# Two cross-attentions in rounds of two jobs

**Trace summary.** One profiled execution on the slowest core, in us unless ns is written; L12 is line 12 of the kernel. 1 busy time (PEld: TensorE's weight loads), 2 busy tenths in 40 slices (PEclk: granted clock), 3 DMA queues, 4 the chain that ended last, 5 costly groups with the idle time before them and its releaser, 6 DMA issues.

```text
span 1430.7 us, 23660 instructions; the slowest of 8 cores (1417.9 to 1430.7 us)
## 1 busy us (share of the span) xinstructions
PE 1359.5 (95%) x9662; PEld 1296.2 (91%) x9662; DVE 497.7 (35%) x1329; ACT 435.3 (30%) x900; POOL 375.9 (26%) x172
## 2 busy tenths in 40 slices
PE   5999988999999999999999999999999999999997
PEld 5899986999997999999999999999998787899996
DVE  6655455352245361222211222222444433321211
ACT  7333333354233354322211222223333221221100
POOL 1212211347310347433333333334222000000000
PEclk9999998999999999999999999999999989899999
DMA  7311203226511227322222222222443045366774
GB/s 211 114 45 45 60 30 99 89 77 204 177 45 30 89 78 219 122 85 75 70 76 91 89 75 88 65 67 79 154 153 116 16 127 169 99 198 204 208 207 151
DMA packets 45448, 157.32 MB, mean 110 GB/s; under 512 B 5688, under 2 KB 9152, under 8 KB 43933
## 3 DMA queue, kind: packets, MB, share of 16 engines
q1 hardware_dynamic: 39100, 134.62, 30.9%
q10 hardware_dynamic: 6241, 21.20, 4.4%
HBM read 147.78 MB, written 8.05 MB: 109 GB/s over the span
## 4 chain that ended last, share of the span: by engine, by line
PE 76%; DVE 5%; DMA 2%; ACT 2%; issue 2%; POOL 1%; DVEq 0%; ACTq 0%
PE psum L959 67%; DMA w_raw<-in_w 2%; PE psum L1077 1%; PE psum L1033 1%; PE psum L1055 1%; PE psum L1016 1%; PE psum L1092 1%; PE psum L1044 1%; POOL w_lo L905 1%; PE psum L1143 1%; DVE p_att L1634 1%; PE psum L1128 0%; PE psum L1153 0%; DVE m_lo L1397 0%; DVE g_lo L1733 0%
## 5 line engine op out<-in xcount | busy, mean ns | idle before, releaser
L905 POOL TENSOR_TENSOR w_lo<-w_raw,w_hi 128x1024 fp32r<-128x1024 f32 (+1 forms) x162 | 375.0, 2318 | 736.5 <-ACT w_hi L1165 736.4
L959 PE MATMUL psum<-h_hi,w_hi 128*128 128x298 f32 (+3 forms) x1248 | 381.6, 306 | 2.7 <-DVE rs L1746 1.9
L959 PE MATMUL psum<-h_hi,w_lo 128*128 128x298 f32 (+3 forms) x1248 | 378.4, 303 | 0.0
L959 PE MATMUL psum<-h_lo,w_hi 128*128 128x298 f32 (+3 forms) x1248 | 378.0, 303 | 0.0
L959 PEld LDWEIGHTS psum<-h_hi,w_hi 128*128 128x128 f32 x1248 | 236.7, 190 | 4.4 <-DVE rs L1746 2.2
L959 PEld LDWEIGHTS psum<-h_hi,w_lo 128*128 128x128 f32 x1248 | 237.1, 190 | 0.6
L959 PEld LDWEIGHTS psum<-h_lo,w_hi 128*128 128x128 f32 x1248 | 236.9, 190 | 0.7
L1165 ACT ACTIVATE w_hi<-w_raw 128x1024 fp32r<-128x1024 f32 (+1 forms) x162 | 161.3, 998 | 158.3 <-PE psum L959 125.8
L959 PE MATMUL psum<-hq,w_raw 128*128 128x178 f32 x896 | 141.5, 317 | 4.9 <-DMA w_raw<-in_w 4.8
L959 PEld LDWEIGHTS psum<-hq,w_raw 128*128 128x128 f32 x896 | 137.3, 191 | 8.4 <-issue 4.1
L959 PE MATMUL psum<-hid_lo,w_hi 128*128 128x298 f32 x352 | 105.7, 300 | 0.0
(11 more groups left out here) (255 smaller groups left out, 1982.9 us busy)
## 6 DMA issues: line engine op xcount, KB each, us to landing
w_raw<-in_w SPq DMA_DIRECT2D x234, 512.0 KB, 3.9
xin<-in_x SPq DMA_DIRECT2D x8, 582.0 KB, 12.7
w_raw<-in_w SPq DMA_DIRECT2D x16, 192.0 KB, 2.4
w_raw<-in_w SPq DMA_DIRECT2D x8, 384.0 KB, 4.0
x<-in_x ACTq DMA_DIRECT2D x1, 2384.0 KB, 13.9
mem<-in_mem ACTq DMA_DIRECT2D x2, 1024.0 KB, 5.6
out_mk<-mk ACTq DMA_DIRECT2D x2, 1024.0 KB, 6.5
out_mv<-mv ACTq DMA_DIRECT2D x2, 1024.0 KB, 4.6
```

Of the source, the lines that this page charges most:

```text
L905: pool.tensor_tensor(buf["w_lo"][:, i % RING, 0:w], buf["w_raw"][:, n % RAW, 0:w], buf["w_hi"][:, i % RING, 0:w].bitcast(F32), ALU.subtrac ...
L959: mm = pe.matmul(out, buf[w][:, slot, c], x[:, kk, a:b], start=(kk == 0 and i == 0), stop=(kk == s.total - 1 and i == len(terms) - 1))
```

**Old kernel.**

| what | value |
|---|---|
| time, median of 3 executions | 1432.75 us |
| profiled execution | 1432.49 us |
| its span, slowest core (of 1417.9 to 1430.7) | 1430.7 us |
| TensorE matmul busy | 1359.5 us (95%) |
| VectorE / ScalarE / GpSimd busy | 497.7 / 435.3 / 375.9 us |
| chain that ended last: TensorE's share | 76% |
| mean granted TensorE clock, slowest core | 0.975 |
| cross-attention of layer 0 (first score to first matmul behind it) | 376.9 to 468.4 us |
| cross-attention of layer 1 | 1181.0 to 1229.1 us |

**Reference program.**

```python
def attend(q, k, v, mask):
    ...
    s = jnp.einsum("...qhgd,...khd->...hgqk", qg, k, preferred_element_type=jnp.float32) * (dh ** -0.5)
    s = jnp.where(mask[..., None, None, :, :], s, NEG_INF)
    lse = jax.nn.logsumexp(s, axis=-1)
    p = jnp.exp(s - lse[..., None]).astype(v.dtype)
    o = jnp.einsum("...hgqk,...khd->...qhgd", p, v).reshape(*lead, tq, h, dh)
    ...

def cross_attn(h, mk, mv, w_q, w_o):        # 4 heads of 256, memory of 256 rows, D = 1024
    bn, L, _ = h.shape
    q = (h @ w_q).reshape(bn, L, CA_HEADS, CA_HEAD_DIM)
    o, _ = attend(q, mk, mv, jnp.ones((L, mk.shape[1]), dtype=bool))
    return o.reshape(bn, L, -1) @ w_o

# in each layer l:
        mk, mv = memory_kv(mem_prompt, norm_mem[l], w_ca_kv[l])
        xp = xp + cross_attn(rms_norm(xp, norm_ca[l]), mk, mv, w_ca_q[l], w_ca_o[l])
        xs = xs + cross_attn(rms_norm(xs, norm_ca[l]), cache_mem_k[l], cache_mem_v[l], w_ca_q[l], w_ca_o[l])
```

**Patch.** Both cross-attentions are ordered by `paired_attention`, which the first and the third attention use already, in place of `attention`, which goes. The values of both jobs of a pair are one step, three rounds behind their scores, into two banks. The query units 2 to 7 stand in rounds 0, 1, 3, 4, 5, 6 of layer 0 (of 10 rounds with scores) and 0, 0, 1, 1, 2, 2 of layer 1 (of 4). The sample's scores come in round 8 and round 4.

```diff
+CA_ROUNDS, CA_ROUNDS_1 = (0, 1, 3, 4, 5, 6), (0, 0, 1, 1, 2, 2)
...
-        self.paired = kind in ("dense", "sparse", "dilated")
+        self.paired = kind != "sample"
...
-    def attention(self, jobs, fills, kind, l, sample_at):
-        n, made, sample, pairs = len(jobs), [], None, 0
-        for s in range(n + 3):
-            if s < n:
-                made.append(self.scores(**jobs[s]()))
-            if s == sample_at:
-                sample = self.sample_scores(kind, l)
-            if 1 <= s <= n:
-                self.normalise(made[s - 1])
-            if s == sample_at + 1:
-                self.normalise(sample)
-            for fill in fills.get(s, ()):
-                fill()
-            if s == sample_at - 1:
-                self.samples += 1
-                self.add("samprep", what=kind, l=l)
-            if 2 <= s <= n + 1:
-                made[s - 2].m = self.mix + (s >= 3)
-                self.transposes(made[s - 2])
-            if s >= sample_at + 2 and pairs < PAIRS:
-                self.sample_values(sample, pairs)
-                pairs += 1
-            if s >= 3:
-                self.values(made[s - 3])
-        for i in range(pairs, PAIRS):
-            self.sample_values(sample, i)
-        return self.add("Sout", what=kind, l=l, splits=[self.new_split()], draw=self.tiles, mixes=self.mix)
...
-            step = len(parts) * (n // 2 - 1) + (1 if n % 2 == 0 else min(3, len(parts) - 1))
-            fills.setdefault(step, []).append(fill)
-        out = sc.attention(jobs, fills, "ca", l, max(fills) + 1)
+            fills.setdefault((CA_ROUNDS if l == 0 else CA_ROUNDS_1)[n - 2], []).append(fill)
+        out = sc.paired_attention(jobs, fills, "ca", l, max(fills) + 2)
...
-            return bank(SECOND_MIX_BANK) if job.kind == "cross" and job.m % 2 else mix_bank
+            return bank(SECOND_MIX_BANK) if job.kind == "cross" and job.pt % 2 else mix_bank
...
-                out = job.m - 1 if job.kind == "cross" else job.m
+                out = job.m
                 if out > 0:
                     pe.wait_ge(sem["mixed_out"], out)
                 sums_read(s)
                 pt = arena("pt", job)
                 q, keys, heads = shape_of(job)
                 if job.kind == "cross":
-                    for c in range(2):
-                        for m in range(2):
-                            ch = P * (2 * job.h + c)
-                            mm = pe.matmul(mix_banks(job)[:, P * c:P * c + q], buf[f"mn{job.l}"][:, m, ch:ch + P],
-                                           pt[:, job.pt, P * m:P * m + q], start=(m == 0), stop=(m == 1))
+                    for job in s.jobs:
+                        for c in range(2):
+                            for m in range(2):
+                                ch = P * (2 * job.h + c)
+                                mm = pe.matmul(mix_banks(job)[:, P * c:P * c + job.q], buf[f"mn{job.l}"][:, m, ch:ch + P],
+                                               pt[:, job.pt, P * m:P * m + job.q], start=(m == 0), stop=(m == 1))
...
-                    for job in s.jobs if job.kind == "dense" else (job,):
+                    for job in s.jobs if job.kind in ("dense", "cross") else (job,):
                         op = copy(mix_place(job)(buf[mix_of(job)[0]]), mixed_values(job))
...
-                        for job in s.jobs if job.kind == "dense" else (job,):
+                        for job in s.jobs if job.kind in ("dense", "cross") else (job,):
                             place = mix_place(job)
                             op = dve.tensor_tensor(place(buf[lo]), mixed_values(job), place(buf[hi]).bitcast(F32), ALU.subtract)
                         op.then_inc(sem["mixed_out"], 1)
```

**Forecast.** TensorE was taken to bound the kernel at both cross-attentions; layer 0 +9 us, layer 1 +2 us and clock +1 us summed to +12 us. As some gaps may overlap others, 1442 us was likeliest, range 1431 to 1451 us.

**Outcome.** The edit cost 1.2% of the run time.

| what | before | changed |
|---|---|---|
| time, median (executions) | 1433.26 us (5) | 1454.7 us (5) |
| ratio, with its 95% interval | | 1.0119 (1.0068 to 1.0169) |
| profiled execution / its span | 1432.49 / 1430.7 us | 1452.54 / 1450.7 us |
| mean granted clock, slowest core | 0.975 | 0.974 |
| TensorE matmul busy, instructions | 1359.5 us, 9662 | 1359.5 us, 9662 |

A forecast was written before the change was run, and what follows sets the result against it.

The forecast's parts named there:

- the mechanism: Cross-attention rounds without a query unit: values wait for ScalarE's copy of the second transpose, made behind both exponentials, about 1.8 us.
- the waits in layer 0: Layer 0's cross-attention: gaps of about 1.8 us behind four rounds, the one skipped and three after the last unit, 8 us.
- Forecast for layer 0: Layer 0's cross-attention: 8 us of gaps, 2 us shared bank, 2 us draws, against some 3 us old idle: net +9 us.
- Layer 1: Layer 1's cross-attention: two such gaps and all four draws at the end, but a loose old end: +2 us.
- The term of 2 us for the two draws: End of layer 0's cross-attention: two of four sample draws follow the last values, four products of 0.43 us with hops.
- The clock: TensorE's granted clock: longer pauses hold it down a little longer, +1 us.
- The rival: Both cross-attentions: old gaps closed, own waits covered; 6 us of idle and 3 us of clock give 1424 us; no separate chance.

**Why the prediction was right or wrong.**

The main cause of the 1.2% is a place in an order. In a round of two jobs the second transpose stands behind both scores, and ScalarE copies it out only behind the exponentials of that round. The next round's values wait for that copy, wherever no query unit lies between: seven waits of 0.4 to 2.7 us, 12.0 us in all. With the second transposes moved ahead of the scores into a bank of their own, these waits fell to 1.2 us and the kernel from 1454.7 to 1431.33 us, level with before (ratio 0.9984, interval 0.9944 to 1.0023).

- The direction was right, and so was the mechanism, which was read from the first attention, already ordered in this way, where the values stood 4.2 us for such a copy. A move of under 2% either way had been given a chance of 0.97.
- The size and the places of the waits in layer 0 were near: forecast about 1.8 us each, from a peak, a bias, an exponential and the copy, behind four rounds; measured at these four places 1.86, 1.86, 2.67 and 1.85 us. Forecast for layer 0 was +9 us of idle time, measured 14.3 less 3.7, so 10.6 us.
- Layer 1 was mis-sized: forecast +2 us, measured 54.3 less 48.1, so 6.1 us (7.3 by the medians of eight cores). The forecast let the loose end of the old order pay for two new waits. But there were three, 1.77, 1.50 and 0.41 us, and nothing was paid back: the idle time grew from 5.1 to 10.8 us. The four draws of the sample, all behind the last values, made the way from the end of the last values to the next unit 6.8 us for 3.0, but they are not the cause: with the second transposes ahead they stood there too, that way was 6.4 us, and layer 1 was level with before (medians 45.4 and 45.3 us).
- The term of 2 us for the two draws behind the last values of layer 0 was mis-sized too. The last pause did grow, from 1.7 to 4.1 us. But with the second transposes ahead it was still 3.7 us, and layer 0 took 91.8 us against 91.3 before, and 91.3 with the sample's scores a round earlier as well: 0.5 us. Moving the sample alone cut the pause to 2.3 us and gave no time that can be told from zero, 1453.81 us.
- The clock was mis-sized: forecast "+1 us", since "longer pauses hold the clock down a little longer", as a cost behind the attention. Instead the clock fell inside it, on the core traced to 0.69 and 0.53 for 9.1 us of layer 0 and to 0.55 and 0.68 for 9.0 us of layer 1. Since the old order had lost time to the clock too, 3.7 us in layer 1, the net price was some 3.1 us: TensorE was busy 2.8 and 0.3 us longer for the same work. With useless matmuls in the pauses these stretches were back at 1.00 and the two attentions 6.0 us shorter (5.6 by the medians).
- The time, forecast at 1442 us and at most 1451, was 1454.7 us by the median; by the ratio to the kernel before, which drifted between executions, it is 1.0119 x 1432.75 = 1449.8 us. Against the 19.5 us by which the two attentions grew in the traces, the forecast sum of 12 fell short by 7.5: 4.1 in layer 1, 1.8 in layer 0's clock (2.8 for 1) and 1.6 in its idle time.
- The rival, 1424 us if pairing closed the old gaps, did not come. Even with the waits of the values down to 1.2 us the two attentions took 138.0 us against 139.4 before, and by the medians of eight cores nothing less: there was next to nothing to win, because the old order, one job at a time with the transposes a step ahead of the values, left TensorE idle only 3.7 of 91.3 us in layer 0 and 5.1 of 48.1 in layer 1.

**What to carry to other kernels.**

Before jobs are grouped, write down for each engine the order in which it will meet the steps, and ask of every hand-over what stands ahead of it on the engine that makes it: a copy of 0.36 us came 1.5 us late because two exponentials were queued first. An order that is free where long work covers it (the query units here) shows its price in the rounds without cover, so count those rounds. Price a pause on TensorE above its length: here 12.0 us of waits drew some 6 us of slow clock after them, which went away when the pauses were filled with useless matmuls. Read such a price on all cores before a story is made of it: in one execution layer 0 took 101.6 us on one core and 107.3 on another, at the same waits.

**What the runs showed of the hardware that was not expected.**

- Pauses of 1.86 and 2.67 us could bring the clock down, with some 8 us of busy TensorE between them: in the changed kernel the 5.5 us behind the second had a clock of 0.69 of 2.4 GHz, a mean of its two levels, 1.2 and 2.4 GHz. With those pauses filled by matmuls it stayed at 2.4 GHz through the same work, and layer 0's attention took 101.6 us on all eight cores. They did not always do it: on core 1 of the same execution, with pauses of 1.87, 2.67 and 2.04 us, the values behind the second took 2.05 us at a clock of 1.00, and layer 0 took 101.6 us there as well, while on core 0 they took 3.78 us and layer 0 107.3 us. The Trainium skill, page "TensorE: Matmul & The Clock Gate", section "A second HAM failure mode: psum-queue depth-cycling", says that frequent short idles between groups of matmuls can make the clock swing between its two levels; the traces agree, with the numbers above.
- A shorter pause did not mean a faster clock. With the sample one round earlier, on the slowest core, the idle time from 464.4 to 484.0 us was 3.6 of 19.6 us and the clock 0.52; in the changed kernel it was 5.7 of 13.2 us from 467.2 to 480.4, with a clock of 1.00 over the first 8.1 us of it. Which arrangement of pauses brings the clock down was not settled here.
